# Gate and up weights in groups of 1024 units with 4 KB runs, two buffers for the split activations, and the last unit turned ahead of other products

## The chip, the cores and the metric

The kernel is one program for one core of a Trainium2 chip. Five engines work in it side by side: TensorE (matrix products, with its weight loads), VectorE, ScalarE, GpSimd and SyncE, which here issues nearly all transfers. Each has its own list of instructions, which it works off in order, and semaphores tie the lists together. The metric is the device time of one execution, in microseconds. Lower is better.

## The reference

Two pre-norm layers on 256 tokens of width 1024, in float32, then a final norm. The first is a mixer (gated convolution and spatial gating) and a dense SwiGLU. The second is attention with a window of 128, and a mixture of 8 experts of which each token takes its best 2. The mixture is what the change is about, and two thirds of the time:

```python
def moe_swiglu(xn, router_w, wg, wu, wd):
    logits = jnp.dot(xf, router_w, preferred_element_type=jnp.float32)
    top_vals, top_idx = lax.top_k(logits, TOP_K)
    gates = jax.nn.softmax(top_vals, axis=-1)
...
    def expert_block(args):
        xb, e = args
        return (jax.nn.silu(xb @ wg[e]) * (xb @ wu[e])) @ wd[e]
```

An expert has wg and wu of 1024 x 3584 and wd of 3584 x 1024, 42 MB in float32, so the eight have 352 MB, and each is read once.

## The kernel before

**Split products.** Every weight matrix and every activation is split in two parts, high and low, since TensorE takes the operands of a fast product at reduced precision (fp32r). ScalarE makes the high part of a piece (`w_hi`, a copy that rounds, line 702), VectorE subtracts it from the raw piece and so makes the low part (`low`, line 1116). A product of two split operands is three products: high x high, high x low, low x high (line 1491).

**Blocks.** Each expert is one block of up to 128 tokens. Blocks 0, 2, 4 and 6 are wide: the 128 token slots hold the tokens of one expert, and a piece costs three products for each 128 rows of weights and 512 columns. Blocks 1, 3, 5 and 7 are narrow: the expert has at most 64 tokens, the high part of the gathered tokens stands in slots 0 to 63 and the low part in 64 to 127, so two products do for three (line 1869). The two halves of the result are then added by a product with a folding matrix: ScalarE copies the bank to `fold_in` (lines 812, 821), TensorE multiplies by `fold` (line 1896). In a narrow block six pieces are split for one half of their columns only; the other half is multiplied raw, in float32, by the unsplit tokens (line 1882).

**Pieces.** A block reads its expert in 42 pieces of 1 MB, a tile of 128 partitions x 2048 numbers each. The hidden width of 3584 is cut in 7 units of 512 columns. A unit has two gate pieces and two up pieces (four blocks of 128 rows x 512 columns, so runs of 2048 bytes in memory) and two down pieces (each partition reads two rows of 1024 numbers that follow each other, runs of 8192 bytes). `expert_pieces` gives their order: gate 0, up 0, gate 1, up 1, down 0, gate 2, up 2, down 1, and so on. SyncE issues the transfer of each piece into a ring of 14 slots (`expert_load`) when TensorE has used the piece 14 places earlier (`piece_used`). `w_hi` has 6 slots, so ScalarE can be at most 6 pieces ahead of TensorE.

**Order on the engines.** The order is written out by hand in the three functions named `expert_block`, one for each engine. `AHEAD` is 5: at the start of a block five of its pieces are split already. Within a unit ScalarE and VectorE first split pieces up to five ahead, then do the unit's own work: the turned unit's high and low part (`hidden_hi`, `hidden_lo`), the copy for the fold, the activation, the product of gate and up (`e_a`, line 1398), and the sum of the outputs of the block before (line 1371). `EARLY` says how many pieces of the next block are split ahead of the low part of the block's last unit. TensorE does, for unit j: gate j, turn of the activation of unit j-1 into bank 6, up j, down j-1, with the folds between. Gate and up of even units stand in banks 0 and 1, those of odd units in banks 2 and 3. There is one `e_a`, one `eT_hi` and one `eT_lo`.

**End of a block.** TensorE turns unit 6 (`transpose_hidden`), then the gathered rows of the next block (`turn_rows`, line 1861), then does the two down pieces of unit 6. The rows come by an indirect transfer, which GpSimd issues when VectorE has written `row_of` (line 1411, in unit 5).

Of the kernel before, what the change touches and what calls it, by code (L numbers as in the profile page):

```python
# [25 lines left out]
P = 128  # L26
# [43 lines left out]
EARLY = 3  # L70
# [23 lines left out]
def expert_pieces(j):  # L94

    g = 0 if j == 0 else 6 * j - 2
    d = 6 * j + 8 if j < EU - 1 else EP - 2
    return g, g + 2, d


WHOLE = tuple(expert_pieces(j)[1] + 1 for j in range(EU - 1))
SPLIT_KT = 2


def split_columns(narrow, q):

    return SPLIT_KT * N if narrow and q in WHOLE else PIECE


def build(nc, x, positions, final_norm_g, ev_norm1_g, ev_w_in, ev_conv_w, ev_ln_g, ev_ln_b,  # L110
# [163 lines left out]
    e_a = sb("e_a", [P, N])  # L274
    eT_hi = sb("eT_hi", [P, 4, P], F32R)
    eT_lo = sb("eT_lo", [P, 4, P], F32R)
# [166 lines left out]
    def _(sp):  # L443
# [27 lines left out]
        def expert_load(wait, e, q):  # L471

            for j in range(EU):
                g, up, d = expert_pieces(j)
                for w, first in ((od_exp_wg, g), (od_exp_wu, up)):
                    if first <= q < first + 2:
                        src = w[0][bass.ds(e, 1), (q - first) * 4 * P:(q - first + 1) * 4 * P, N * j:N * j + N]
                        src, nk = src.rearrange("o (k p) n -> p (o k) n", p=P), 4
                if d <= q < d + 2:
                    r0 = N * j + 2 * P * (q - d)  # L480
                    src = od_exp_wd[0][bass.ds(e, 1), r0:r0 + 2 * P, :]
                    src, nk = src.rearrange("o (p k) n -> p (o k) n", p=P), 2
# [104 lines left out]
    def _(act):  # L587
# [160 lines left out]
        def square_half(a, half):  # L748
# [4 lines left out]
            nc.scalar.activation(e_a[:], h[:, a, N * half:N * half + N], ACT.Square,  # L753
# [41 lines left out]
        def hidden_hi(b, j, narrow):  # L795
            w = HALF if narrow else P
            act.wait_ge(e_t, count(b, EU, j + 1))
            nc.scalar.copy(eT_hi[:, :, 0:w], bank[6][:].rearrange("p (k s) -> p k s", k=4)[:, :, 0:w]).then_inc(eT_hi_ready, 1)

        def expert_block(b, narrow, follows):  # L800
# [3 lines left out]
            for j in range(EU):  # L804
                g, up, d = expert_pieces(j)
                expert_his(b, at, min(g + 2 + AHEAD, EP), narrow)
                at = min(g + 2 + AHEAD, EP)
                if j:
                    hidden_hi(b, j - 1, narrow)
                act.wait_ge(piece_used, count(b, EP, FRONT + g + 2))  # L810
                if narrow:
                    nc.scalar.copy(fold_in[:, 0, :], bank[2 * (j % 2)][:]).then_inc(halves_in, 1)
# [1242 lines left out]
```

## Time and profile before

| what | value |
|---|---|
| median of 3 runs | 1293.09 us (1292.77 to 1294.0) |
| the profiled execution | 1290.65 us |
| its span, first to last instruction | 1288.9 us |
| mean granted TensorE clock | 0.992 |
| TensorE busy | 1246.8 us (97%) |
| VectorE busy | 1088.5 us (84%) |
| ScalarE busy | 882.2 us (68%) |
| bytes moved | 422.85 MB |

The expert blocks run from about 380 us to 1275 us. The busy time of TensorE is modelled at the ends of its products, so small gaps do not show in it. A row of a group gives the number of instructions, their busy time and mean, and the idle time of the engine just before them.

### The profile page before, as it was taken

Reading aid. Unit: us, or ns where it says so; the run is one execution under the profiler, and the core shown is the slowest. Engines: PE = TensorE matmul, PEld = TensorE weight load, DVE = VectorE, ACT = ScalarE, POOL = GpSimd, SP = SyncE. Lnnn points to the kernel's source line nnn. Section 1 sums busy time; section 2 is a strip of 40 time slices with the busy share of each in tenths; the row PEclk is TensorE's granted clock in tenths of the full one; section 3 lists DMA queues with packets and bytes.
Section 4 is the critical chain, followed back from the end, with each engine's and each line's share of the span. In section 5 each row is a group of like instructions: output and inputs, shape, how many; then the busy total and the mean of one; then the engine's idle time right before and its main releaser. Section 6 shows DMA issues by size and latency. Waiting matters only on the chain.

```text
span 1288.9 us, 16324 instructions
## 1 busy us (share of the span) xinstructions
PE 1246.8 (97%) x6370; PEld 1023.1 (79%) x6370; DVE 1088.5 (84%) x979; ACT 882.2 (68%) x777; POOL 40.5 (3%) x54
## 2 busy tenths in 40 slices
PE   8999999999999999999999999999999989999995
PEld 7989999987887887777888777788877768887774
DVE  6786555577859997999998899998889998888996
ACT  6354444454457677988767788877679887767894
POOL 0000000000000000002000000200000000000000
PEclk9999999999999999999999999999999989999998
DMA  9757555553079999999999999999999999999992
GB/s 327 262 175 239 196 197 195 192 186 130 1 270 398 397 398 355 400 397 398 398 397 392 395 397 399 395 397 398 389 398 397 400 396 397 397 389 392 397 400 90
DMA packets 181012, 422.85 MB, mean 328 GB/s; under 512 B 8768, under 2 KB 41024, under 8 KB 166592
## 3 DMA queue, kind: packets, MB, share of 16 engines
q1 hardware_dynamic: 178848, 415.83, 86.4%
q0 software_dynamic: 1072, 3.67, 0.9%
q10 hardware_dynamic: 1008, 2.24, 0.5%
q8 instruction: 52, 0.85, 0.3%
q14 instruction: 32, 0.26, 0.1%
HBM read 419.61 MB, written 2.10 MB: 327 GB/s over the span
## 4 chain that ended last, share of the span: by engine, by line
PE 67%; DVE 26%; DMA 3%; issue 2%; ACT 2%; SPq 0%; DVEq 0%; ACTq 0%
PE bank L1491 54%; DVE low L1116 20%; PE bank L1869 6%; DMA ring<-in_od_exp_wu 2%; PE bank L1938 1%; DVE e_a L1398 1%; DVE low L902 1%; DVE h L1371 1%; PE bank L1536 1%; PE bank L1882 1%; DMA ring<-in_ev_w_in 1%; PE bank L1719 1%; DVE eT_hi L1361 1%; ACT w_hi L702 1%; PE bank L1740 1%
## 5 line engine op out<-in xcount | busy, mean ns | idle before, releaser
L1116 DVE TENSOR_TENSOR low<-ring,w_hi 128x2048 fp32r<-128x2048 f32 x336 | 730.5, 2215 | 60.0 <-ACT w_hi L702 59.5
L702 ACT CAST w_hi<-ring 128x2048 fp32r<-128x2048 f32 x336 | 615.0, 1850 | 130.4 <-PE bank L1491 95.8
L1491 PE MATMUL bank<-w_hi,gT_hi 128*128 128x512 f32 x448 | 177.0, 395 | 0.9 <-DVE gT_lo L1354 0.9
L1491 PE MATMUL bank<-low,gT_hi 128*128 128x512 f32 x448 | 176.9, 395 | 0.0
L1491 PE MATMUL bank<-w_hi,gT_lo 128*128 128x512 f32 x448 | 175.7, 392 | 0.0
L1869 PE MATMUL bank<-w_hi,gT_hi 128*128 128x512 f32 x400 | 159.2, 398 | 0.0
L1869 PE MATMUL bank<-low,gT_hi 128*128 128x512 f32 x400 | 157.7, 394 | 0.0
L902 DVE TENSOR_TENSOR low<-ring,w_hi 128x2048 fp32r<-128x2048 f32 x55 | 124.8, 2286 | 15.7 <-ACT w_hi L600 15.5
L1491 PE MATMUL bank<-xT_hi,w_hi 128*128 128x256 f32 x448 | 124.1, 277 | 0.0
L1491 PE MATMUL bank<-xT_lo,w_hi 128*128 128x256 f32 x448 | 123.7, 276 | 0.0
L1491 PE MATMUL bank<-xT_hi,low 128*128 128x256 f32 x448 | 123.7, 276 | 0.0
L600 ACT CAST w_hi<-ring 128x2048 fp32r<-128x2048 f32 x55 | 102.3, 1907 | 6.3 <-DMA ring<-in_ev_w_in 3.5
L1491 PEld LDWEIGHTS bank<-w_hi,gT_hi 128*128 128x128 f32 x448 | 84.3, 188 | 19.1 <-DVE gT_lo L1354 1.1
L1491 PEld LDWEIGHTS bank<-w_hi,gT_lo 128*128 128x128 f32 x448 | 84.2, 188 | 18.7
L1869 PE MATMUL bank<-w_hi,eT_hi 128*128 128x512 f32 x224 | 90.5, 404 | 8.2 <-DVE eT_hi L1361 8.2
L1491 PEld LDWEIGHTS bank<-low,gT_hi 128*128 128x128 f32 x448 | 84.0, 188 | 18.1
L1491 PE MATMUL bank<-w_hi,eT_hi 128*128 128x512 f32 x224 | 88.9, 397 | 6.2 <-DVE eT_lo L1364 6.2
L1869 PE MATMUL bank<-low,eT_hi 128*128 128x512 f32 x224 | 90.1, 402 | 0.0
L1491 PE MATMUL bank<-low,eT_hi 128*128 128x512 f32 x224 | 89.2, 398 | 0.0
L1491 PE MATMUL bank<-w_hi,eT_lo 128*128 128x512 f32 x224 | 88.4, 395 | 0.0
L1869 PEld LDWEIGHTS bank<-low,gT_hi 128*128 128x128 f32 x400 | 75.2, 188 | 16.4
L1869 PEld LDWEIGHTS bank<-w_hi,gT_hi 128*128 128x128 f32 x400 | 75.5, 189 | 15.8
(287 smaller groups left out, 1747.8 us busy)
## 6 DMA issues: line engine op xcount, KB each, us to landing
ring<-in_od_exp_wg SPq DMA_DIRECT2D x112, 1024.0 KB, 14.9
ring<-in_od_exp_wu SPq DMA_DIRECT2D x112, 1024.0 KB, 14.3
ring<-in_od_exp_wd SPq DMA_DIRECT2D x112, 1024.0 KB, 13.8
ring<-in_ev_ffn_wg SPq DMA_DIRECT2D x11, 1024.0 KB, 5.2
ring<-in_ev_ffn_wu SPq DMA_DIRECT2D x11, 1024.0 KB, 5.1
ring<-in_ev_ffn_wd SPq DMA_DIRECT2D x11, 1024.0 KB, 4.8
ring<-in_ev_w_in SPq DMA_DIRECT2D x9, 1024.0 KB, 11.9
ring<-in_od_w_qkv SPq DMA_DIRECT2D x5, 1024.0 KB, 5.1
```

Of the source, the lines that this page charges most:

```text
L600: nc.scalar.copy(w_hi[:, p % SPLITS, :], ring_a[p % RING_A][:]).then_inc(hi_ready, 1)
L702: nc.scalar.copy(w_hi[:, (FRONT + q) % SPLITS, c], ring[q % RING][:, c]).then_inc(hi_ready, 1)
L902: nc.vector.tensor_tensor(low_a[p % RING_A][:], ring_a[p % RING_A][:], w_hi[:, p % SPLITS, :].bitcast(F32), ALU.subtract).then_inc(lo_read ...
L1116: nc.vector.tensor_tensor(low[q % RING][:, c], ring[q % RING][:, c], w_hi[:, (FRONT + q) % SPLITS, c].bitcast(F32), ALU.subtract).then_inc ...
L1361: nc.vector.tensor_tensor(eT_hi[:, :, HALF:P], src[:, :, 0:HALF], eT_hi[:, :, 0:HALF].bitcast(F32), ALU.subtract).then_inc(eT_lo_ready, 1)
L1371: nc.vector.tensor_tensor(hs, hs, dst_bank[:], ALU.add).then_inc(e_added, 1)
L1398: nc.vector.tensor_tensor(e_a[:], e_a[:], bank[2 * (j % 2) + 1][:], ALU.mult).then_inc(e_act, 1)
L1491: ins = mm(dst, fixed, moving, start=start and i == 0, stop=stop and i == 2)
L1536: ins = mm(dst[:, T * c:T * c + T], w[:, k, P * c:P * c + P], t[:, k, :], start=half + c + k + i == 0, stop=k == KT - 1 and i == 2, skip_g ...
L1719: ins = mm(s[:, w * j:w * j + w], qT[:, hq // 2, P * a:P * a + P], kT[:, hq // QPK, hq % 2, 0:w], start=False, stop=j == n - 1)
L1740: ins = mm(o, probsT[:, i % 2, P * c:P * c + P], qkv[:, kt, v0:v0 + HD], start=kt == 0, stop=kt == a)
L1869: ins = mm(dst, t, w[i], start=start and i == 0, stop=stop and i == 1)
```

## The change

The 7 units are put in four groups of two, two, two and one. A gate or up piece of a pair of units is two blocks of 128 rows x 1024 columns, so its runs in memory are 4096 bytes; a group of two units has four gate and four up pieces. In the last group, of one unit, they are as before. The down pieces are as before, in another place in the order (`DOWN`). Gate products of a group stand in banks 0 and 1, up products in banks 2 and 3. `e_a`, `eT_hi` and `eT_lo` have two buffers, while the turned units share bank 6: the turn of a unit waits for the low part of the one before. `EARLY` is 2 in place of 3. The turn of the last unit, and of the next block's rows, stands ahead of the second down piece of unit 5. The rows are asked for in the third group.

```diff
-EARLY = 3
+EARLY = 2
...
-def expert_pieces(j):
-
-    g = 0 if j == 0 else 6 * j - 2
-    d = 6 * j + 8 if j < EU - 1 else EP - 2
-    return g, g + 2, d
...
+GROUPS = ((0, 4, 2), (8, 12, 2), (20, 24, 2), (32, 34, 1))
+DOWN = (16, 18, 28, 30, 36, 38, 40)
...
+WHOLE = tuple(up + i for _, up, units in GROUPS if units == 2 for i in (1, 3))
...
-    e_a = sb("e_a", [P, N])
-    eT_hi = sb("eT_hi", [P, 4, P], F32R)
-    eT_lo = sb("eT_lo", [P, 4, P], F32R)
+    e_a = sb("e_a", [P, 2, N])
+    eT_hi = sb("eT_hi", [P, 2, 4, P], F32R)
+    eT_lo = sb("eT_lo", [P, 2, 4, P], F32R)
...
+                    if first <= q < first + 2 * units:
+                        nk = KT // (2 * units)
+                        src = w[0][bass.ds(e, 1), (q - first) * nk * P:(q - first + 1) * nk * P,
+                                   2 * N * c:2 * N * c + N * units].rearrange("o (k p) n -> p (o k) n", p=P)
...
+            for s, (g, up, units) in enumerate(GROUPS):
+                pieces = 2 * units
+                expert_his(b, at, min(g + pieces + AHEAD, EP), narrow)
+                at = min(g + pieces + AHEAD, EP)
+                if s:
+                    hidden_hi(b, 2 * s - 2, narrow)
+                act.wait_ge(piece_used, count(b, EP, FRONT + g + pieces))
                 if narrow:
-                    nc.scalar.copy(fold_in[:, 0, :], bank[2 * (j % 2)][:]).then_inc(halves_in, 1)
+                    if s:
+                        act.wait_ge(halves_done, count(nb, 2 * EU, 4 * s))
+                    for c in range(units):
+                        nc.scalar.copy(fold_in[:, c, :], bank[c][:]).then_inc(halves_in, 1)
                 else:
-                    nc.scalar.activation(e_a[:], bank[2 * (j % 2)][:], ACT.Silu).then_inc(e_silu, 1)
+                    silu(2 * s)
...
+                past = min(up + pieces + (1 if narrow else 0) + AHEAD, EP)
+                expert_los(b, at, past, narrow)
+                at = past
+                if s < 2:
+                    add_scattered(n, 2 * s + 1, bank[7], 2 * s + 1)
+                for m in units_of(s):
+                    dve.wait_ge(e_silu, count(b, EU, m + 1))
...
         def transpose_hidden(b, j):
             pe.wait_ge(e_act, count(b, EU, j + 1))
+            if j:
+                pe.wait_ge(eT_lo_ready, count(b, EU, j))
...
+                for i in range(pieces):
+                    expert_in(b, up + i, up, units, value, narrow)
+                    if i == units - 1:
+                        if s:
+                            transpose_hidden(b, 2 * s - 1)
+                        if narrow:
+                            fold_halves(nb, 4 * s, gate)
...
+                    expert_down(b, 2 * s - 2, 0, narrow)
+                    if narrow:
+                        fold_halves(nb, 4 * s + units, value)
+                    expert_down(b, 2 * s - 2, 1, narrow)
+                    expert_down(b, 2 * s - 1, 0, narrow)
+                    if s == len(GROUPS) - 1:
+                        transpose_hidden(b, EU - 1)
+                        if follows is not None and by_rows(later(b)):
+                            turn_rows(later(b), follows == "narrow")
...
+                    expert_down(b, 2 * s - 1, 1, narrow)
```

TensorE at the end of the wide block 2, before: the last product of the second down piece of unit 5, the turn of unit 6 (line 1938), the turn of the next rows (line 1861), and the first product of the down pieces of unit 6.

```order
L1491 MATMUL bank<-low,eT_hi 128x512
L1938 MATMUL bank<-ident,e_a 128x128 [waits e_act]
L1938 MATMUL bank<-ident,e_a 128x128 x3
L1861 MATMUL bank<-ident,xn 128x64 [waits rows_landed3]
L1861 MATMUL bank<-ident,xn 128x64 x7
L1491 MATMUL bank<-w_hi,eT_hi 128x512 [waits lo_ready,eT_lo_ready]
```

The same place after (lines 1513, 1963 and 1883 for 1491, 1938 and 1861), from the last product of the first down piece of unit 5 on.

```order
L1513 MATMUL bank<-low,eT_hi 128x512
L1963 MATMUL bank<-ident,e_a 128x128 [waits eT_lo_ready,e_act]
L1963 MATMUL bank<-ident,e_a 128x128 x3
L1883 MATMUL bank<-ident,xn 128x64 [waits rows_landed3]
L1883 MATMUL bank<-ident,xn 128x64 x7
L1513 MATMUL bank<-w_hi,eT_hi 128x512 [waits lo_ready]
```

After, the turns stand between the first and the second down piece of unit 5: the product behind them waits for its own piece alone, no more for the low part of unit 6.

VectorE in the last third of the narrow block 3, before, from the product of unit 5 on: low parts (line 1116), low parts of turned units (line 1361), the product of gate and up (line 1398), the low part of the next tokens (line 1354).

```order
L1398 TENSOR_TENSOR e_a<-e_a,bank 128x512 [waits halves_done,e_silu]
L1410 COPY gate_slot<-bank 128x1 [waits located]
L1411 CAST row_of<-bank 128x1
L1116 TENSOR_TENSOR low<-ring,w_hi 128x2048 [waits hi_ready] x4
L1361 TENSOR_TENSOR eT_hi<-bank,eT_hi 128x4x64 [waits eT_hi_ready]
L1116 TENSOR_TENSOR low<-ring,w_hi 128x2048 [waits hi_ready]
L1398 TENSOR_TENSOR e_a<-e_a,bank 128x512 [waits halves_done,e_silu]
L1116 TENSOR_TENSOR low<-ring,w_hi 128x2048 [waits hi_ready] x2
L1361 TENSOR_TENSOR eT_hi<-bank,eT_hi 128x4x64 [waits eT_hi_ready]
L1116 TENSOR_TENSOR low<-ring,w_hi 128x2048 [waits hi_ready]
L1354 TENSOR_TENSOR gT_lo<-bank,gT_hi 128x512 [waits gT_hi_ready] x2
```

The same after, from the products of units 4 and 5 on (lines 1431, 1131, 1377 and 1369 for 1398, 1116, 1361 and 1354).

```order
L1431 TENSOR_TENSOR e_a<-e_a,bank 128x512 [waits halves_done,e_silu] x2
L1434 COPY gate_slot<-bank 128x1 [waits located]
L1435 CAST row_of<-bank 128x1
L1131 TENSOR_TENSOR low<-ring,w_hi 128x2048 [waits hi_ready] x5
L1377 TENSOR_TENSOR eT_hi<-bank,eT_hi 128x4x64 [waits eT_hi_ready]
L1131 TENSOR_TENSOR low<-ring,w_hi 128x2048 [waits hi_ready]
L1377 TENSOR_TENSOR eT_hi<-bank,eT_hi 128x4x64 [waits eT_hi_ready]
L1131 TENSOR_TENSOR low<-ring,w_hi 128x2048 [waits hi_ready] x2
L1431 TENSOR_TENSOR e_a<-e_a,bank 128x512 [waits halves_done,e_silu]
L1131 TENSOR_TENSOR low<-ring,w_hi 128x2048 [waits hi_ready] x2
L1377 TENSOR_TENSOR eT_hi<-bank,eT_hi 128x4x64 [waits eT_hi_ready]
L1369 TENSOR_TENSOR gT_lo<-bank,gT_hi 128x512 [waits gT_hi_ready] x2
```

The split of unit 4 now stands behind five low parts, with those of units 4, 5 and 6 still to come. Between the product of unit 6 and its split there are two low parts, before and after.

## Rows read from the trace of the kernel before

**Rows 1.** The page's slices: GB/s in 40 equal slices of the span.

```profile
GB/s 327 262 175 239 196 197 195 192 186 130 1 270 398 397 398 355 400 397 398 398 397 392 395 397 399 395 397 398 389 398 397 400 396 397 397 389 392 397 400 90
```

**Rows 2.** The chain that ended last, by engine.

```profile
PE 67%; DVE 26%; DMA 3%; issue 2%; ACT 2%; SPq 0%; DVEq 0%; ACTq 0%
```

**Rows 3.** Stretches: length, busy time (count) of each engine, clock, DMA, GB/s.

```profile
605.00:827.00 222.00, 217.63 (x954) 170.41 (x953) 206.55 (x141) 175.59 (x136) 12.07 (x2) 1.00 1.04 397
827.00:1055.00 228.00, 221.79 (x958) 173.26 (x957) 209.55 (x141) 179.13 (x137) 5.45 (x2) 0.99 1.04 396
```

**Rows 4.** TensorE in time: turns of rows, start and length [idle before].

```profile
497.60 0.71 PE L1861 MATMUL bank<-ident,xn 64*128 64x64 f32 x8
...
600.05 1.09 PE L1861 MATMUL bank<-ident,xn 128*128 128x128 f32 x8 [1.94 <-DMA xn<-token_rows,row_of]
...
721.57 0.71 PE L1861 MATMUL bank<-ident,xn 64*128 64x64 f32 x8
...
822.30 1.09 PE L1861 MATMUL bank<-ident,xn 128*128 128x128 f32 x8 [1.91 <-DMA xn<-token_rows,row_of]
...
943.83 0.71 PE L1861 MATMUL bank<-ident,xn 64*128 64x64 f32 x8
...
1045.33 1.04 PE L1861 MATMUL bank<-ident,xn 128*128 128x128 f32 x8
...
1171.30 0.71 PE L1861 MATMUL bank<-ident,xn 64*128 64x64 f32 x8
```

**Rows 5.** The chain in time: raw products (narrow block), 48 products (wide block).

```profile
1009.27 1.86 PE bank L1882 x4
...
1055.09 11.00 PE bank L1491 x48
```

**Rows 6.** Stretches, columns as in 3: the narrow block 3.

```profile
732.50:823.60 91.10, 88.18 (x371) 64.11 (x370) 90.59 (x64) 81.59 (x70) 9.36 (x1) 1.00 1.04 398
```

**Rows 7.** VectorE in time, one unit of the narrow block 3.

```profile
760.08 4.49 DVE L1116 TENSOR_TENSOR low<-ring,w_hi 128x2048 fp32r<-128x2048 f32 x2
...
765.67 7.83 DVE L1116 TENSOR_TENSOR low<-ring,w_hi 128x1024 fp32r<-128x1024 f32 x4
773.42 0.42 DVE L1361 TENSOR_TENSOR eT_hi<-bank,eT_hi 128x256 fp32r<-128x256 f32 x1
773.75 4.49 DVE L1116 TENSOR_TENSOR low<-ring,w_hi 128x2048 fp32r<-128x2048 f32 x2
```

**Rows 8.** End of the third pair: ScalarE, TensorE in time, and stretches.

```profile
1046.86 1.90 ACT L702 CAST w_hi<-ring 128x2048 fp32r<-128x2048 f32 x1 [1.09 <-DMA ring<-in_od_exp_wu]
...
1049.55 0.55 PE L1869 MATMUL bank<-w_hi,eT_hi 128*128 128x512 f32 x1 [3.18 <-DVE eT_hi L1361]
...
1040.00:1045.00 5.00, 5.00 (x18) 3.98 (x17) 3.77 (x3) 3.76 (x4) 0.00 (x0) 0.70 1.06 388
...
1050.00:1055.00 5.00, 5.00 (x17) 3.93 (x16) 5.00 (x4) 3.63 (x3) 0.00 (x0) 0.67 1.05 388
```

**Rows 9.** Stretches: gate and up pieces, then twice with down pieces.

```profile
665.00:670.00 5.00, 5.00 (x23) 4.06 (x23) 5.00 (x5) 2.82 (x3) 0.00 (x0) 1.00 1.05 387
670.00:675.00 5.00, 5.00 (x25) 4.10 (x24) 4.03 (x3) 3.27 (x2) 0.00 (x0) 1.00 1.06 420
...
800.00:805.00 5.00, 5.00 (x18) 2.81 (x17) 5.00 (x4) 4.39 (x5) 0.00 (x0) 1.00 1.03 424
```

**Rows 10.** End of the first wide block: TensorE in time, and a stretch.

```profile
499.71 0.50 PE L1491 MATMUL bank<-w_hi,eT_hi 128*128 128x512 f32 x1 [1.40 <-DVE eT_lo L1364]
...
500.00:505.00 5.00, 5.00 (x16) 3.91 (x16) 1.54 (x2) 2.24 (x4) 0.00 (x0) 0.66 0.86 321
```

**Rows 11.** ScalarE in time, narrow block 3: high parts, a fold copy, high parts.

```profile
730.75 3.71 ACT L702 CAST w_hi<-ring 128x2048 fp32r<-128x2048 f32 x2
734.36 0.59 ACT L812 CAST fold_in<-bank 128x512 fp32r<-128x512 f32 x1
734.83 2.86 ACT L702 CAST w_hi<-ring 128x1024 fp32r<-128x1024 f32 x2
```

**Rows 12.** TensorE in time: the last down products of the last block.

```profile
1270.63 0.50 PE L1869 MATMUL bank<-w_hi,eT_hi 128*128 128x512 f32 x1 [0.92 <-DVE eT_hi L1361]
```

More of the change, by code:

```diff
@@ L824, in expert_block @@
+                expert_his(b, at, min(up + pieces + AHEAD, EP), narrow)
+                at = min(up + pieces + AHEAD, EP)
+                if narrow:
+                    act.wait_ge(piece_used, count(b, EP, FRONT + up + pieces))
+                    for c in range(units):
+                        nc.scalar.copy(fold_in[:, c, :], bank[units + c][:]).then_inc(halves_in, 1)
             expert_his(b, at, EP, narrow)
@@ L1412, in expert_block @@
             expert_los(b, at, EP, narrow)
-            early = EARLY - 1 if narrow else EARLY
             if follows is not None:
-                expert_los(later(b), 0, early, follows == "narrow")
+                expert_los(later(b), 0, EARLY, follows == "narrow")
             hidden_lo(b, EU - 1, narrow)
             if follows is not None:
-                expert_los(later(b), early, EARLY, follows == "narrow")
                 gathered_lo(later(b), follows == "narrow")
@@ L1893, in fold_halves @@
-        def fold_halves(nb, j, i, dst):
-            pe.wait_ge(halves_in, count(nb, 2 * EU, 2 * j + i + 1))
-            mm(dst[:], fold[:], fold_in[:, i, :], start=False, stop=True, skip_group_check=True).then_inc(halves_done, 1)
+            for kk in range(nk):
+                k = nk * (q - first) + kk
+                for c in range(units):
+                    col = slice(N * c, N * c + N)
+                    if narrow and q in WHOLE and kk == nk - 1:
+                        raw = ring[q % RING][:].rearrange("p (k n) -> p k n", k=nk)
+                        ins = mm(dst[c][0:HALF, :], gT_whole[:, k, :], raw[:, kk, col], start=False, stop=True,
+                                 skip_group_check=True)
+                        continue
+                    w = (hi_of(q, nk)[:, kk, col], lo(FRONT + q, nk)[:, kk, col])
+                    if narrow:
+                        ins = both_halves(dst[c][:], w, gT_hi[:, k, :], k == 0, True)
+                    else:
+                        ins = mm3(dst[c][:], True, w, (gT_hi[:, k, :], gT_lo[:, k, :]), k == 0, k == KT - 1)
@@ L1898, in expert_down, with fold_halves @@
+            ins.then_inc(piece_used, 1)
+        def fold_halves(nb, first, dst):
+            for c in range(len(dst)):
+                pe.wait_ge(halves_in, count(nb, 2 * EU, first + c + 1))
+                mm(dst[c][:], fold[:], fold_in[:, c, :], start=False, stop=True,
+                   skip_group_check=True).then_inc(halves_done, 1)
         def expert_down(b, j, i, narrow):
-            q = expert_pieces(j)[2] + i
+            q = DOWN[j] + i
             if i == 0:
@@ L1974, in expert_block @@
+                if s == 2 and by_rows(later(b)):
                     pe.wait_ge(pickT_ready, count(b, 1, 1))
```

217 lines of the change are left out of this document (96 added, 121 removed).

## The prediction

> **What bounds the kernel now.** I read the slices of the page first. From slice 13 on the transfers move 390 to 400 GB/s with hardly a pause [rows 1]: these are the eight expert blocks, whose 336 pieces of 1 MB pass through a ring of 14 slots. Yet the chain that ended last is 67% TensorE, 26% VectorE and 3% DMA [rows 2]. Both can be true where three engines need nearly the same time, and the busy times say so: in 222 us, one wide and one narrow block, TensorE is busy 217.6, VectorE 206.6, and the DMA engines all the time [rows 3].
>
> Next the turning points, at which TensorE turns the rows of the next block [rows 4]. Wide blocks end at 497.60, 721.57, 943.83 and 1171.30, narrow ones at 600.05, 822.30 and 1045.33. So the last three wide blocks take 121.52, 121.53 and 125.97 us, the narrow ones 102.45, 100.73 and 101.50.
>
> A wide block is bound by TensorE: 48 products in a row take 11.00 us, 0.229 each [rows 5]; a piece is 12 of them, 2.75 us, 40 pieces 110, two pieces of the block before 3.7, and turns, scatters and picks bring it to about 120.
>
> A narrow block is bound by VectorE: of the 91.1 us from 732.5 it is busy 90.6 [rows 6]. One unit shows the pattern [rows 7]: two low parts from 760.08 with product and sum to 765.67, then three low parts and one of half size in 7.75, and the split of the turned unit. A full one is 2.20 (4.49 for two, which overlap by their ends), so the half one is 1.15, product and sum 1.19 together, the split 0.33: 13.67 us per unit. TensorE needs for the same unit five pieces of 8 products (1.84 each), a half piece (0.92, and 1.86 for its four raw products [rows 5]), folds, scatter and turn: 13.3 us.
>
> DMA comes third: the 84 pieces of a pair are 88.08 MB, at 397 GB/s 221.9 us, while the two blocks consume them in 121.5 + 100.7 = 222.2. The ring is full at the start and loses a little in each pair. In the third it is empty: ScalarE waits for one landing after the other, up to 1046.86, TensorE stands still for 3.18 us, and its granted clock is 0.70 and 0.67 (between its levels of 1.2 and 2.4 GHz) in two stretches of 5 us [rows 8].
>
> **The change: longer runs.** Gate and up pieces get runs of 4096 bytes instead of 2048; down pieces keep 8192. In stretches with gate and up pieces DMA moves 387 GB/s, in those with a pair of down pieces 420 to 424 [rows 9]. I take a time per byte of which one part falls with the run's length: it falls by 1/387 - 1/422 = 0.000214 from 2 to 8 KB, which is three quarters of the part, so the part is 0.000286 at 2 KB and 0.000143 at 4: 1/(0.002584 - 0.000143) = 410 GB/s. The bounds are 387 (no gain) and 422 (as 8 KB). A pair has 56 such pieces, 58.7 MB: 151.7 us become 143.2, and the floor of a pair about 213 us. The ring never empties again. What this is worth is not 8.5 us a pair, but what starvation costs now: 125.97 - 121.52 = 4.5 us in the last wide block and 101.50 - 100.73 = 0.8 in the narrow one before it, **-5.3 us**. Late next are VectorE in narrow and TensorE in wide blocks, and their work stays.
>
> The Trainium skill, in "DMA: Bandwidth & Descriptors", section Specifications, says that line rate is reached from 512 bytes per transfer on. By that the longer runs would bring nothing. The trace speaks against it, as 387 and 422 stand side by side.
>
> **The change: the early turn.** Before, at the end of a wide block, TensorE turns the last unit and the rows and then waits 1.40 us for the low part, in each of four blocks [rows 10]. After, a down piece of 2.75 us lies between, which covers ScalarE's split (0.48) and VectorE's (0.60). But the narrow block that follows is VectorE's. Count from the end of the third last down piece: before, that is 721.57 less the turn (0.39) and a piece, 718.4, and VectorE is free for its sixth piece at 732.4, 14.0 us later. After, I reckon 13.3 us, with a full piece done in place of a half one: 0.7 + 1.05 = 1.7 us at most reach VectorE. At the end of a narrow block nothing is won: the last split still stands behind two low parts of the next block. Its gathered rows are asked for a group earlier, which takes a wait of 1.9 us away [rows 4], but a wait for that split stood right behind it.
>
> **The change: groups of two units.** The number of products, of low parts (36 full, 6 half), folds and copies stays; their order moves. I followed a narrow block, piece by piece, from that same zero, with ScalarE at 1.80 us a high part and 0.48 a copy or activation [rows 11]. A high part starts at the earliest when TensorE is six pieces behind. The last gate piece of the second group (11) is used at 35.2. ScalarE then has high part 16 ready (35.1), splits the turned unit at 36.0, makes two fold copies in a row (37.0, before: one) and has high part 17 at 38.8; VectorE is free at 38.0. There are three such places: 0.9, 0.5 and, at the last unit, 0.7 us, 2.1 in all, which eats the 1.7. Bounds per narrow block: none of these waits, -1.7, or a high part late by one copy more in each of the three, +1.5. I take 0.
>
> One wait is new and long. The turn of unit 5 waits until unit 4 is split, as both use one bank, and on VectorE that split stands behind five full low parts. The products of the third group end at 80.6; 5 x 2.20 + 0.33 more is 91.9. TensorE has used piece 30 at 79.3 and 34 at 87.1: it stands still for **4.8 us** in each narrow block. Queued behind it are the last unit's fold and up piece, the down pieces, and, through the used counts, the high parts. VectorE meanwhile makes low parts, so the stall costs nothing by itself. It may through the clock: 3.18 us of idleness were followed by 0.67 over 5 us, that is 5 x 0.33 = 1.65 us of TensorE's work; idle times of 1.4 to 1.9 were followed by a lower clock two times in seven. At low clock the last up piece, its copy and the last high part come later, and the block's end by about 1.6 us. Bounds 0 and 4 x 1.6 = 6.4; I take half, **+3.2 us**.
>
> The first narrow block took 102.45 for 100.73 us: after the 1.40 of idleness the clock was 0.66 over 5 us [rows 10]. This idleness goes, **-1.7 us**. In the tail 0.92 us of waiting before the last down products [rows 12] are partly covered by the down piece, **-0.3 us**.
>
> **Sum.** -5.3 - 1.7 - 0.3 + 0 + 3.2 = -4.1 us against the profiled execution of 1290.65 us (span 1288.9): 1286.6. The median of the runs lies 2.44 us above it. Their work is the same, so the gap can only be more waiting and low clock, of which some goes; I give back one: 1293.09 - 4.1 - 1.0 = **1288.0 us**.
>
> **Rivals.** (1) *The runs change nothing*: DMA stays at 387 GB/s, a pair needs its 222 us and the 5.3 stay: 1293.09 + 1.2 = 1294. Against it is that 2 and 8 KB differ [rows 9]; for it, that no row shows 4 KB at full load. This is the outcome by the rule of the Trainium skill above. 0.12.
> (2) *Slower, a ring of waits in narrow blocks*: high parts wait for used pieces, TensorE for VectorE's split, VectorE for high parts. After the 4.8 us stall TensorE has used nothing for the time of two high parts, so VectorE runs dry. It decides from a narrow block of 100.73 + 7.3/4 = 102.6 us on. With 3 us of waits and 1.6 of clock in each: 4 x 4.6 - 7.3 = +11, 1304; with half of that excess 1297. For it: VectorE has no slack there [rows 6]. Against: it has five low parts to do during the stall. 0.19.
> (3) *The stall lowers the clock each time*: 1293.09 - 7.3 + 6.4 - 1 = 1291. 0.17.
> (4) *No stall hurts and the early turn brings its 1.7 each time*: 1293.09 - 7.3 - 4 x 1.7 - 1 = 1278. 0.10. My forecast with its surroundings, 1282 to 1290.5: 0.42.
>
> **Chances.** 0.2%, 2.6 us, is about what a measurement can tell from no change. Faster (below 1290.5): my forecast, (4) and a part of (3) and (2), 0.56. Within: most of (3), (1), a part of (2), 0.25. Slower (over 1295.7): the rest of (2) and of (1), 0.19. The range, 1279 to 1298, takes in (1), (3), nearly all of (4) and the nearer half of (2).
>
> **What would show it.** Right: stretches of gate and up pieces at about 410 GB/s; DMA below full in stretches where the ring is full; the last wide block at 121.5 us; no waits for landings in the third pair; a stall of 4 to 5 us of TensorE before the turn of unit 5 in narrow blocks, with VectorE busy. Wrong: 387 GB/s as before; narrow blocks over 102.6 us with VectorE waiting for high parts; or narrow blocks below 99.

## The result and the profile after

| | before | after |
|---|---|---|
| median, runs side by side on one chip | 1292.93 us (14 runs) | 1296.13 us (14 runs) |
| profiled span | 1288.9 us | 1293.3 us |
| mean granted clock | 0.992 | 0.987 |
| three narrow blocks | 102.45, 100.73, 101.50 us | 102.60, 102.95, 103.45 us |
| three wide blocks | 121.52, 121.53, 125.97 us | 121.58, 121.56, 121.59 us |

The ratio of after to before is 1.0023, with a 95% interval of 1.0013 to 1.0032. The change makes the kernel 0.23% slower; 0.4% faster was forecast. The time lies in the stated range of 1279 to 1298 us, but on the other side of no change. Blocks are measured as in [rows 4], from turn to turn. In the chain that ended last VectorE has 18% and DMA 1%, where it was 26% and 3% [rows 2]. Two lines of the page, the slices of GB/s [rows 1] and the landing of a gate piece (count, size, microseconds from issue):

```profile
GB/s 327 260 175 237 196 196 195 195 184 126 1 288 413 406 382 367 414 408 409 412 399 359 378 414 407 409 413 400 366 372 414 407 409 413 385 363 374 414 337 52
ring<-in_od_exp_wg SPq DMA_DIRECT2D x112, 1024.0 KB, 9.3
```

The rate is 407 to 414 GB/s where before stood 390 to 400, and a gate piece lands 9.3 us after its issue, where it took 14.9. The dips to 359 to 385 lie late in the wide blocks and at the start of the narrow ones (680 to 700 and 720 to 730 us, for one): a wide block uses its 42 pieces in 121.6 us, which is 362 GB/s, less than the transfers can bring, so the ring fills up and they wait for TensorE.

TensorE in time: the first product after each long wait [microseconds, released by], and the turns of rows that end the blocks.

```profile
495.97 0.71 PE L1883 MATMUL bank<-ident,xn 64*128 64x64 f32 x8
588.45 1.10 PE L1963 MATMUL bank<-ident,e_a 128*128 128x128 f32 x4 [4.18 <-DVE eT_hi L1377]
598.57 1.04 PE L1883 MATMUL bank<-ident,xn 128*128 128x128 f32 x8
720.15 0.71 PE L1883 MATMUL bank<-ident,xn 64*128 64x64 f32 x8
812.62 0.81 PE L1963 MATMUL bank<-ident,e_a 128*128 128x128 f32 x4 [4.18 <-DVE eT_hi L1377]
823.10 1.04 PE L1883 MATMUL bank<-ident,xn 128*128 128x128 f32 x8
944.66 0.71 PE L1883 MATMUL bank<-ident,xn 64*128 64x64 f32 x8
1037.14 1.10 PE L1963 MATMUL bank<-ident,e_a 128*128 128x128 f32 x4 [4.18 <-DVE eT_hi L1377]
1048.11 1.04 PE L1883 MATMUL bank<-ident,xn 128*128 128x128 f32 x8
1169.70 0.71 PE L1883 MATMUL bank<-ident,xn 64*128 64x64 f32 x8
1261.59 1.10 PE L1963 MATMUL bank<-ident,e_a 128*128 128x128 f32 x4 [4.03 <-DVE eT_hi L1377]
```

Each wait over 4 us is the turn of unit 5 behind the split of unit 4. Around it, stretches (columns as in [rows 3], clock third from the right): two stretches of gate and up pieces in a wide block, then those at and behind the stalls of the second to fourth narrow block.

```profile
610.00:615.00 5.00, 5.00 (x24) 4.10 (x23) 5.00 (x5) 3.54 (x3) 0.00 (x0) 1.00 1.02 407
640.00:645.00 5.00, 5.00 (x25) 4.16 (x24) 3.73 (x3) 3.88 (x4) 0.00 (x0) 1.00 1.03 410
...
810.00:815.00 5.00, 2.38 (x9) 2.02 (x10) 5.00 (x4) 1.48 (x3) 2.97 (x1) 0.81 1.03 412
815.00:820.00 5.00, 5.00 (x20) 4.02 (x19) 2.85 (x3) 4.25 (x4) 0.00 (x0) 0.85 1.03 410
1035.00:1040.00 5.00, 2.86 (x9) 2.50 (x10) 4.52 (x4) 1.68 (x3) 2.48 (x1) 0.50 1.03 410
1040.00:1045.00 5.00, 5.00 (x19) 3.95 (x19) 2.82 (x2) 4.03 (x4) 0.00 (x0) 0.82 1.03 408
1265.00:1270.00 5.00, 5.00 (x19) 3.97 (x18) 3.31 (x2) 2.92 (x3) 0.00 (x0) 0.79 0.04 5
```

TensorE's clock is below full behind every stall, and VectorE, busy all through the stall, is not behind it: it does 2.8 us of work in the 5 that follow. VectorE and ScalarE in time, the second narrow block of the table:

```profile
801.05 11.09 DVE L1131 TENSOR_TENSOR low<-ring,w_hi 128x2048 fp32r<-128x2048 f32 x5
812.06 0.42 DVE L1377 TENSOR_TENSOR eT_hi<-bank,eT_hi 128x256 fp32r<-128x256 f32 x1
812.39 2.28 DVE L1131 TENSOR_TENSOR low<-ring,w_hi 128x2048 fp32r<-128x2048 f32 x1
814.59 0.42 DVE L1377 TENSOR_TENSOR eT_hi<-bank,eT_hi 128x256 fp32r<-128x256 f32 x1
816.31 2.29 DVE L1131 TENSOR_TENSOR low<-ring,w_hi 128x2048 fp32r<-128x2048 f32 x1 [1.30 <-ACT w_hi L703]
819.46 2.29 DVE L1131 TENSOR_TENSOR low<-ring,w_hi 128x2048 fp32r<-128x2048 f32 x1 [0.85 <-ACT w_hi L703]
...
807.37 1.91 ACT L703 CAST w_hi<-ring 128x2048 fp32r<-128x2048 f32 x1
813.47 0.37 ACT L799 CAST eT_hi<-bank 128x256 fp32r<-128x256 f32 x1 [4.18 <-PE bank L1963]
813.90 0.60 ACT L804 ACTIVATE e_a<-bank 128x512 f32<-128x512 f32 x1
814.39 1.89 ACT L703 CAST w_hi<-ring 128x2048 fp32r<-128x2048 f32 x1
```

ScalarE stands still as long as TensorE does: its next instruction is the high part of unit 5, which waits for the very turn that is stalled. So no high part is made between 809.3 and 814.39. VectorE lives on the two it has, and then waits 1.30 and 0.85 us for the next. The waits of ScalarE for the landings of expert pieces (9.2 us in all for up, 6.5 for down and 3.6 for gate pieces before) are down to one of 3.5 us, at the very first gate piece.

### The profile page after: what moved, and what is told of

Read it like the earlier page. It is cut to its first block, busy times and chain, and to the rows that moved or that the text cites. A ratio compares the mean times of both kernels' runs of the same rounds, so it can differ in the third digit from the quotient of the medians.

```text
span 1293.3 us, 16364 instructions
## 1 busy us (share of the span) xinstructions
PE 1249.9 (97%) x6366; PEld 1027.9 (79%) x6370; DVE 1089.0 (84%) x979; ACT 880.4 (68%) x777; POOL 53.8 (4%) x54
## 3 DMA queue, kind: packets, MB, share of 16 engines
q10 hardware_dynamic: 1008, 2.24, 0.6%
## 4 chain that ended last, share of the span: by engine, by line
PE 75%; DVE 18%; issue 3%; ACT 2%; DMA 1%; SPq 0%; DVEq 0%; ACTq 0%
PE bank L1513 55%; DVE low L1131 13%; PE bank L1891 11%; PE bank L1904 2%; PE bank L1963 2%; ACT w_hi L703 1%; DVE e_a L1431 1%; DVE low L917 1%; PE bank L1558 1%; DMA ring<-in_ev_w_in 1%; PE bank L1741 1%; PE bank L1918 1%; PE bank L1969 1%; PE bank L1970 0%; DVE h L1387 0%
## 5 line engine op out<-in xcount | busy, mean ns | idle before, releaser
L1513 PE MATMUL bank<-low,eT_hi 128*128 128x512 f32 x224 | 88.3, 394 | 0.0
L1891 PE MATMUL bank<-low,eT_hi 128*128 128x512 f32 x224 | 88.2, 394 | 0.0
```

Of the source, the lines that this page charges most:

```text
L1513: ins = mm(dst, fixed, moving, start=start and i == 0, stop=stop and i == 2)
L1891: ins = mm(dst, t, w[i], start=start and i == 0, stop=stop and i == 1, skip_group_check=True)
```

## The experiments

Two questions were open. First, what makes the narrow blocks 103 us long: the low clock behind the stall, the dry spell of VectorE, or the groups' late high parts? The theory was the stall, with both of its effects; the rival was the groups. Second, do the longer runs bring anything, or only the order? All ratios are to the kernel before, run in the same session on the same chip. Lines of code are told by their function, since edits shift the numbers.

**e1_split_early**: the split of unit 4 on VectorE stands behind three low parts instead of five. Nothing else moves.

```diff
             for s, (g, up, units) in enumerate(GROUPS):
...
-                expert_los(b, at, min(g + pieces + AHEAD, EP), narrow)
-                at = min(g + pieces + AHEAD, EP)
+                held = 2 if narrow and s == 3 else 0
+                expert_los(b, at, min(g + pieces + AHEAD, EP) - held, narrow)
+                at = min(g + pieces + AHEAD, EP) - held
                 if s:
                     hidden_lo(b, 2 * s - 2, narrow)
+                expert_los(b, at, at + held, narrow)
+                at += held
```

> The changed kernel, with one thing moved on VectorE: in the last group of a narrow block the split of unit 4 stands behind three low parts instead of five. Theory A (the split's place holds TensorE for 4.18 us, and its lower clock and VectorE's dry time of 2.15 us after it come from that): the stall falls below 1 us, the clock stays at full, narrow blocks fall from 102.6-103.4 to about 100.5 us, and with the tail's 3 us this is 8 to 10 us less than the changed kernel: about 1287 us. Theory B (the order of the groups as such, ScalarE's copies in pairs, costs the time; the stall is only idleness of an engine that is not the bound): the stall goes and the time stays within 2 us of 1296.

Measured: 1288.13 us (1286.09 to 1290.39, 8 runs), ratio 0.996 (0.9947 to 0.9973). The stall is gone and the three narrow blocks take 100.50 us each. TensorE in time:

```profile
809.48 0.65 PE L1966 MATMUL bank<-ident,e_a 128*128 128x128 f32 x4
...
821.26 0.74 PE L1966 MATMUL bank<-ident,e_a 128*128 128x128 f32 x4 [2.88 <-DVE e_a L1434]
```

The stretches of the second narrow block and of the five microseconds where after has a stall:

```profile
721.34:821.84 100.50, 97.52 (x413) 71.76 (x413) 96.07 (x70) 87.63 (x76) 7.17 (x1) 1.00 1.01 401
810.00:815.00 5.00, 5.00 (x24) 4.09 (x23) 5.00 (x3) 5.00 (x6) 0.00 (x0) 1.00 1.03 410
```

TensorE still stands still once per narrow block, for 2.88 us, ahead of the turn of unit 6. At that place VectorE has the block's last low parts and the product to make, and sets the block's end. This idleness is not free either: the wide blocks behind it take 121.66, 121.98 and 121.98 us, up to 0.4 more than in after. The late high parts of the groups are untouched by this edit, and a narrow block is yet no longer than the 100.73 us of before: as the cause of the growth the rival falls. Two places of an instruction list were worth 8.0 us (1296.13 to 1288.13; by the ratios 8.1).

**e2_filler**: the stall stays, but TensorE is given products to do in it, whose result nobody reads.

```diff
+                        if narrow and s == 3:
+                            for f in range(18):
+                                mm(bank[3][:], gT_hi[:, 0, :], gT_hi[:, 0:4, :], start=True, stop=True)
                         if s:
                             transpose_hidden(b, 2 * s - 1)
```

> The changed kernel, with 18 products of 0.229 us whose result nobody reads put on TensorE where it stands still for 4.18 us in narrow blocks. The wait stays, the idleness goes. Theory A in its clock form (the lower clock after the stall makes the loss): the clock stays at full after the stall, each narrow block and the tail get 1.6 us shorter, 6.5 in all, about 1290 us. Theory A in its wait form (VectorE runs dry as high parts were not started during the stall, whatever the clock): less than 3 us, 1293 to 1295. Theory B: no change, 1296.

Measured: 1290.58 us (1289.81 to 1293.33, 12 runs), ratio 0.9982 (0.9972 to 0.9993). Narrow blocks take 101.74, 101.74 and 101.75 us. TensorE, then VectorE in time:

```profile
810.45 4.27 PE L2019 MATMUL bank<-gT_hi 128*128 128x512 f32 x18
814.79 0.72 PE L1963 MATMUL bank<-ident,e_a 128*128 128x128 f32 x4
...
818.24 4.58 DVE L1131 TENSOR_TENSOR low<-ring,w_hi 128x2048 fp32r<-128x2048 f32 x2 [1.06 <-ACT w_hi L703]
```

The stretch of the stall:

```profile
810.00:815.00 5.00, 4.93 (x23) 3.80 (x22) 5.00 (x4) 1.46 (x1) 5.00 (x1) 1.00 1.03 411
```

The turn comes as late as with the stall, but the clock stays at full. This parts the two effects: 103.0 (the mean of after) - 101.74 = 1.3 us of a narrow block were the clock, and 101.74 - 100.50 = 1.2 what the late turn costs at full clock. In the tail, from the last turn of rows to the end, the clock weighs more: 123.60 us in after, 121.32 here, 121.71 in e1. By the ratios the products nobody reads win back 5.3 of the 8.1 us.

Both effects reach the block's length by one way, the waits of VectorE for high parts. For the second narrow block of the table its busy time and its waits add up to the length within 0.02 us:

| kernel | length | VectorE busy | waits, start of block | waits, groups | waits behind the stall |
|---|---|---|---|---|---|
| before | 100.73 | 96.85 | 3.57 | 0 (0.32 for a fold) | no stall |
| after | 102.95 | 96.39 | 2.24 | 2.18 | 2.15 |
| e2_filler | 101.74 | 96.26 | 2.24 | 2.18 | 1.06 |
| e1_split_early | 100.50 | 96.07 | 2.25 | 2.18 | none |

In the other two narrow blocks of after the dry spell is 1.81 and 2.66 us, in e2 it is 1.06 each time. So half of the dry spell of after is itself due to the clock: the slower TensorE is late with what ScalarE waits for, and the high parts come later still.

**e6_before_4k**: the kernel before, with gate and up pieces of the first six units read as 256 rows x 1024 columns, in runs of 4096 bytes. The numbers land in other places than the products expect, so the outputs mean nothing; the work and its order are those of before.

```diff
+                        if j < EU - 1:
+                            r0 = 2 * P * (2 * (j % 2) + q - first)
+                            src = w[0][bass.ds(e, 1), r0:r0 + 2 * P, 2 * N * (j // 2):2 * N * (j // 2) + 2 * N]
+                            src, nk = src.rearrange("o (k p) n -> p (o k) n", p=P), 2
```

> The kernel before, with only the runs changed: gate and up pieces of units 0 to 5 are read as 256 rows x 1024 columns (runs of 4096 bytes) into the same slots in the same order, every byte of the weights once. The blocks of columns are then not those that the products mean, so the experts' outputs are not the reference's; the work is the same. If the longer runs bring what the prediction says: gate and up stretches at 408 to 412 GB/s, no waits for landings at the third pair, the last wide block at 121.5 us in place of 126, 4 to 6 us less than before: 1287 to 1289. If longer runs bring nothing: 387 GB/s and 1293.

Measured: 1291.26 us (1287.88 to 1295.69, 12 runs), ratio 0.9986 (0.9973 to 0.9999). The rate is 406 to 414 GB/s and the waits for landings are gone, yet only 2.0 us come of it, where 4 to 6 were expected. The last wide block falls from 125.97 to 122.93 us, but the narrow ones take 101.16, 102.75 and 102.27: what DMA no longer holds up, the waits for the last split and for the gathered rows hold up. TensorE waits 2.38, 2.39 and 3.46 us for the gathered rows and 1.35 to 1.40 us for each split; behind three of these seven waits the clock is low (0.66 at 600:605, and the two below), behind the other four it is 1.00. Before, the 1.40 us at the end of the first wide block had a low clock behind it and here the 1.35 us at that place had none, so the shorter first narrow block is in part chance. TensorE in time, at the end of a narrow block:

```profile
1049.50 0.76 PE L1865 MATMUL bank<-ident,xn 128*128 128x128 f32 x5 [3.46 <-DMA xn<-token_rows,row_of]
```

Two stretches behind such waits, the first behind a wait for the split at 725.49:

```profile
725.00:730.00 5.00, 4.51 (x13) 3.55 (x14) 2.32 (x4) 1.65 (x3) 0.00 (x0) 0.67 0.72 287
1050.00:1055.00 5.00, 5.00 (x20) 4.05 (x19) 4.55 (x4) 4.18 (x4) 0.00 (x0) 0.66 1.04 418
```

**e5_late_turn**: the turns of the last unit and of the next rows stand behind both down pieces of unit 5 again.

```diff
                     expert_down(b, 2 * s - 1, 0, narrow)
+                    expert_down(b, 2 * s - 1, 1, narrow)
                     if s == len(GROUPS) - 1:
                         transpose_hidden(b, EU - 1)
...
-                    expert_down(b, 2 * s - 1, 1, narrow)
```

> The changed kernel with the last unit (and the next rows) turned at the end again, behind both down pieces of unit 5. By the prediction the early turn takes 1.40 us from TensorE at the end of each of four wide blocks, of which VectorE gets up to 1.7 with EARLY = 2: undone, the 1.40 us waits are back and the time is 2 to 6 us more, 1298 to 1302. Rival, from the tail of the changed kernel and of the first experiment, where TensorE stands still ahead of the early turn with a down piece behind it: in narrow blocks the early turn loses what it wins in wide ones, and the time is the same within 1.5 us, with a tail shorter by about 0.7 us.

Measured: 1301.29 us (1299.96 to 1302.29, 6 runs), ratio 1.0061 (1.0044 to 1.0078): 5.2 us over after (by the ratios 4.9). So the early turn does bring time, and less than the 6.8 (4 x 1.7) that the prediction set as its most. It does not lie where the prediction put it: narrow blocks take 102.95, 102.74 and 102.74 us, as after, and wide ones 122.50, 122.66 and 122.72, 1.0 more. The waits of TensorE for the last split come back with 0.8 us each, not with 1.40. VectorE waits four times for the high part of the last wide unit, 2.3 us each, ahead of its low parts for the next block.

**e7_both**: e1, with one high part made ahead of the pair of fold copies, and the routing's `weigh_experts` moved behind the products of the first group.

```diff
+                    expert_his(b, at, at + 1, narrow)
+                    at += 1
                     for c in range(units):
                         nc.scalar.copy(fold_in[:, c, :], bank[c][:]).then_inc(halves_in, 1)
...
-                if first and s == 0:
-                    weigh_experts()
...
                     nc.vector.tensor_tensor(e_a[:, m % 2], e_a[:, m % 2], bank[units + m % 2][:], ALU.mult).then_inc(e_act, 1)
+                if first and s == 0:
+                    weigh_experts()
```

> The first experiment and two more moves: in groups of a narrow block ScalarE makes one more high part ahead of the pair of fold copies, and in the first block VectorE weighs the experts after the products of the first group instead of ahead of the sums. Theory A with the prediction's reckoning (0.9 us late high part in the second group, 1.5 us of TensorE waiting at 404 us in the first block): 2 to 4 us less than the first experiment, 1283 to 1285. If the fold copies are then late for TensorE instead: no gain or up to 2 us more than the first experiment.

Measured: 1286.76 us (1284.96 to 1290.99, 5 runs), ratio 0.9948 (0.9932 to 0.9965). The median is 1.4 us below that of e1, but the intervals of the two overlap, and the trace shows no gain from either move. Narrow blocks stay at 100.50, 100.50 and 100.63 us, because the edit did not do what it was made for: it split the waits for high parts up and left their sum. In the second narrow block of the table they were 0.26, 0.27, 0.88 and 0.77 us in e1, 2.18 in all; here they are 2.13:

```profile
746.44 5.69 DVE L1133 TENSOR_TENSOR low<-ring,w_hi 128x2048 fp32r<-128x2048 f32 x3 [0.29 <-ACT w_hi L703]
757.53 2.29 DVE L1133 TENSOR_TENSOR low<-ring,w_hi 128x2048 fp32r<-128x2048 f32 x1 [0.28 <-ACT w_hi L703]
762.83 2.29 DVE L1133 TENSOR_TENSOR low<-ring,w_hi 128x2048 fp32r<-128x2048 f32 x1 [0.47 <-ACT w_hi L703]
766.37 4.49 DVE L1133 TENSOR_TENSOR low<-ring,w_hi 128x2048 fp32r<-128x2048 f32 x2 [0.32 <-ACT w_hi L703]
771.63 2.29 DVE L1133 TENSOR_TENSOR low<-ring,w_hi 128x2048 fp32r<-128x2048 f32 x1 [0.77 <-ACT w_hi L703]
```

With 2.24 us at the start of the block and 96.14 us of work the length is again 100.5. The other move was aimed at a wait of TensorE in the first block of after, behind the routing work. The first row shows it in after, the second what stands in e7:

```profile
404.10 0.47 PE L1969 MATMUL bank<-ey_hi,pickT 128*128 128x512 f32 x1 [1.51 <-DVE h L1387]
...
431.24 0.49 PE L1974 MATMUL bank<-ey_hi,pickT 128*128 128x512 f32 x1 [1.41 <-DVE h L1389]
```

The wait at 404 is gone, and one of nearly the same length has come a group later.

**e8_three**: e7, and in the last block alone, which no block follows, the turn of unit 6 stands behind both down pieces of unit 5.

```diff
+                    if s == len(GROUPS) - 1 and follows is None:
+                        expert_down(b, 2 * s - 1, 1, narrow)
                     if s == len(GROUPS) - 1:
                         transpose_hidden(b, EU - 1)
...
-                    expert_down(b, 2 * s - 1, 1, narrow)
+                    if s < len(GROUPS) - 1 or follows is not None:
+                        expert_down(b, 2 * s - 1, 1, narrow)
```

> The fourth kernel of the first set (split of unit 4 behind three low parts, a high part ahead of the fold copies, weighing later) and, in the last block alone, the turn of unit 6 behind both down pieces of unit 5. If the 2.88 us of TensorE waiting ahead of that turn cost the tail a down piece: 0.7 to 1.5 us less than without, about 1285.5. If the tail is set by the split alone: no difference, 1286.8.

Measured: 1282.84 us (1282.43 to 1287.69, 6 runs), ratio 0.9922 (0.9906 to 0.9939), the lowest median of this study. From the last turn of rows to the end it takes 119.62 us; e7 took 121.70, e1 121.71 and after 123.60. In e1 and e7 TensorE had waited there for the product of gate and up, 2.88 and 2.44 us, with a down piece queued behind the wait. So 2.1 us are shown, more than the 0.7 to 1.5 expected; the ratios say 3.4, and the rest has no cause shown, as the intervals of e7 and e8 meet. Early pays for the last unit's turn where a block follows (e5), and in this order it costs where none does. In e5, where the stall is there too, the late turn made no shorter tail: 121.8 us from a turn that stands 2.75 us later.

**e3_two_2k and e4_two_4k**: each piece of after in two transfers, once with runs of 2048 and once of 4096 bytes for gate and up; down pieces were cut in two halves of 64 partitions in both.

```diff
+            for i in range(2):
+                if not gate_or_up:
+                    part = (slice(HALF * i, HALF * i + HALF), slice(0, 2), slice(0, D))
```

> The changed kernel with the runs undone: each piece comes in two transfers, a gate or up piece of a pair of units as two halves of 512 columns (runs of 2048 bytes), a down piece as two halves of the partitions (runs of 8192 bytes). Order and work are those of the changed kernel. Theory R (2048-byte runs move 387 GB/s, and the ring runs empty as in the kernel before): DMA 395 to 398 GB/s over a pair, waits for landings late in the third pair, 2 to 5 us more than its twin with 4096 bytes. Rival (the groups of four pieces, not the runs, decide; or 387 comes from the number of transfers): as its twin within 1 us.

> The twin: the changed kernel with each piece in two transfers too, but a gate or up piece as two blocks of 128 rows x 1024 columns (runs of 4096 bytes). Expected as the changed kernel: 1296 us within 2, gate and up stretches at 408 to 412 GB/s. If two transfers a piece cost by themselves, it shows here, and the twins differ by the runs alone.

Measured: 1625.51 us (1621.67 to 1654.44, 5 runs, ratio 1.2542) and 1632.21 us (4 runs, spread from 1599.84 to 1638.20, so that the two times can't be compared). Neither theory had such a time in it: the way the down pieces were cut drowned the question. The group of ScalarE's high parts in e3, with its idle time and who ended most of it:

```profile
L712 ACT CAST w_hi<-ring 128x2048 fp32r<-128x2048 f32 x336 | 618.1, 1845 | 508.3 <-DMA ring<-in_od_exp_wd 231.4
```

A stretch of down pieces in e3:

```profile
605.00:610.00 5.00, 0.00 (x0) 0.00 (x0) 1.22 (x1) 2.06 (x2) 0.00 (x0) 0.56 0.98 245
```

The 16 DMA engines are busy all the time and move 245 GB/s. In stretches of gate and up pieces, on 128 partitions, e3 has 379 to 388 and e4 has 406 to 412, so the rates already part by the length of the runs; the times say nothing of it. So the pair was made again, with down pieces left whole.

**e9_two_2k_gu and e10_two_4k_gu**: e8, with gate and up pieces of the pair groups in two transfers of 512 KB, cut by columns (runs of 2048 bytes) or by rows (4096).

```diff
+            for i in range(2 if paired(q) else 0):
+                part = (slice(0, P), slice(0, 2), slice(N * i, N * i + N)) if True else (slice(0, P), slice(i, i + 1), slice(0, 2 * N))
```

This is e9; e10 has `False` in the place of `True`.

> e8_three with each gate and up piece of the three pair groups fetched in two transfers of 512 KB, one for each half of its columns: runs of 2048 bytes again, all 128 partitions; down pieces in one transfer as they were. If the length of the runs sets the rate: 384 to 395 GB/s in stretches of gate and up pieces (before: 387; after: 410), so the pieces of a pair of blocks take 84 x 1048576 bytes at some 400 GB/s = 220 us against the 222.4 us that the order of e8_three needs (100.5 + 121.9); the supply and the order are nearly even, and the span grows by some 1 to 4 us over e8_three (1282.8), mostly in the wide blocks. If the runs bring nothing by themselves (the rival of the prediction), this kernel and e10_two_4k_gu are the same within 0.1%.

> As e9_two_2k_gu, with the two transfers of a piece cut by its rows of 128 instead: as many transfers of the same size, runs of 4096 bytes. If the run length sets the rate: 405 to 412 GB/s in stretches of gate and up pieces, and the time of e8_three within 1 us (1282.8). If it is the number of transfers and not the run length that counts, it has the rate and the time of e9_two_2k_gu.

Measured: 1293.68 us (1291.89 to 1298.51, 11 runs), ratio 1.0007 (0.9992 to 1.0022), for short runs; 1283.62 us (1283.01 to 1286.23, 5 runs), ratio 0.9919 (0.9902 to 0.9935), for long ones. The same order of work, the same number and size of transfers: the length of the runs alone is worth 10.1 us. Stretches of gate and up pieces of e9, then of e10:

```profile
605.00:610.00 5.00, 5.00 (x23) 4.08 (x23) 5.00 (x4) 5.00 (x5) 0.00 (x0) 1.00 1.05 387
```

```profile
605.00:610.00 5.00, 5.00 (x23) 4.12 (x22) 5.00 (x3) 5.00 (x5) 0.00 (x0) 1.00 1.03 410
```

I had expected 1 to 4 us for e9, counting the supply against the need of a pair. A starved ring was dearer than that. ScalarE waits for landings, and from there on TensorE and the clock follow; e9's third narrow block takes 105.75 us and its tail 124.00. ScalarE, then TensorE in time in that block:

```profile
1031.18 1.90 ACT L716 CAST w_hi<-ring 128x2048 fp32r<-128x2048 f32 x1 [0.91 <-DMA ring<-in_od_exp_wd]
...
1033.95 1.10 PE L1981 MATMUL bank<-ident,e_a 128*128 128x128 f32 x4 [3.06 <-DVE eT_hi L1392]
1037.11 0.80 PE L1936 MATMUL bank<-fold_in,fold 128*128 128x512 f32 x1 [2.06 <-ACT fold_in L836]
```

Two stretches there:

```profile
1035.00:1040.00 5.00, 2.94 (x8) 2.31 (x8) 5.00 (x3) 4.39 (x5) 0.00 (x0) 0.50 1.02 396
1040.00:1045.00 5.00, 5.00 (x17) 3.92 (x16) 4.16 (x4) 3.52 (x4) 0.00 (x0) 0.68 1.05 388
```

Neither half of the change stands by itself: runs without the order (e6) bring 2.0 us, the mended order with short runs (e9) nothing, both together (e8, e10) 10 to 11.

## Why the prediction was wrong

The span grew by 1293.3 - 1288.9 = 4.4 us, where the sum had said -4.1. Its terms against the traces, in us:

| term | predicted | measured | from |
|---|---|---|---|
| landings in the third pair | -5.3 | -5.4 | last wide block -4.4, third narrow 101.50 to 100.50 without the stall (e1) |
| first narrow block | -1.7 | -1.95 | 102.45 to 100.50 (e1) |
| groups and early turn, other blocks | 0 | -0.1 | 100.73 to 100.50 (e1), wide blocks +0.05 each |
| the stall, four times | +3.2 | +9.4 | 2.10, 2.45, 2.95 (after less e1), tail 123.60 to 121.71 |
| the tail without the stall | -0.3 | +1.4 | 120.35 to 121.71 |
| first wide block | 0 | +1.1 | end at 495.97 against 494.85 |

(The turn stands one down piece, 2.75 us, earlier than before; 120.35 and 494.85 are the figures of before brought to that place.) The right-hand column adds up to the +4.4.

**The step that failed** is the cost of the stall. Its place, its cause and nearly its length were as forecast: 4.18 us where 4.8 was reckoned. Wrong was "VectorE meanwhile makes low parts, so the stall costs nothing by itself". That looked at the queue of VectorE and not at that of ScalarE, where the high part of the turned unit waits for the stalled turn, so that no weights are split during the stall. VectorE uses up its store of high parts and is dry behind it, for 1.81, 2.15 and 2.66 us in the three narrow blocks of the table; 1.2 us of each block are there at full clock too (e2 less e1). And the clock, of whose 1.6 us I took half, fell in all four blocks, for 0.9, 1.2 and 1.7 us in these three and 2.3 in the tail (after less e2). Together the stall cost 9.4 us where the sum had 3.2; without it (e1) the change is a gain of 0.4%. So rivals (2) and (3) came true together: the narrow blocks, 103.0 us on average, lie just over the 102.6 at which (2) was said to decide. The times given for (2), 1297 to 1304, were too high, since it put 3 us of waits and 1.6 of clock on every block, 4.6 in all, where 2.1 to 2.95 came.

**The longer runs** went as forecast, against rival (1): 407 to 412 GB/s where 410 stood, no waits in the third pair, the last wide block at 121.59 us. (The 56 pieces of the floor are 48, as the last unit of each block keeps its 2048 bytes; the floor of a pair is then about 214 us in place of 213, which changes nothing.) The rule of the Trainium skill ("DMA: Bandwidth & Descriptors", Specifications), that line rate is reached from 512 bytes on, isn't borne out here: 387 GB/s at 2 KB and 410 at 4 KB with the same transfers (e9, e10). What the sum didn't see is that this saving is tied to the order.

**The groups** delay high parts by 0.26, 0.27, 0.88 and 0.77 us of VectorE's time in the second narrow block, 2.2 in all for the 2.1 reckoned. Against this the waits at the start of the block fall from 3.57 to 2.24 us, a wait of 0.32 for a fold is gone, and VectorE has 0.5 to 0.8 us less to do between the two turns: the cancelling that the prediction took as 0 came as -0.23 (100.73 before to 100.50 in e1). e5 shows that the early turn is worth having, but its gain lies in the wide blocks.

**The tail** was told by one wait of 0.92 us. The turn of unit 6 was moved past a down piece there too, but no next block profits; TensorE waits 2.88 us for the product of gate and up with that piece queued behind (e1), and the clock is 0.67 behind it. **The first block** has the 1.51 us wait at 404.10 of a sum behind `weigh_experts`, which the prediction didn't follow. It can't be called the cause of the +1.1: from the first turn of rows to the end of the first wide block it is 137.0 us before (brought to the same place), 138.0 after and still 138.1 in e7, where that wait is gone and another has come. What makes the +1.1 stays open. **The gap** between median and profiled span fell from 4.0 (1292.93 - 1288.9) to 2.8 us, for which 1.0 had been given back; a gap between a median and one profiled execution is partly chance.

Still open is what a narrow block would take without the waits for high parts, 4.4 us of its 100.50 in e1 and e7: VectorE has no other wait there, and no run took these away.

## What to carry to other kernels

Price a stall by all the queues that stop with it, not by the engine that is named: an engine that still works through the stall can starve right behind it, when its supplier waits for the same event. A faster transfer is worth what the order can take: measure it with the order mended, and test the halves of a change both alone and together before dropping the whole. Add up the busy time and the waits of the engine that bounds a stretch: when they make its length, they are the list of what there is to win, and they tell whether an edit removed a wait or only moved it. Moving an instruction earlier pays where something follows that needs it, and costs where nothing does.

## What the runs showed of the hardware

- Each idle time of 4.03 to 4.18 us of TensorE in after was followed by a granted clock of 0.79 to 0.87 in the next whole stretch of five microseconds (4 of 4). Idle times of 2.88 us in e1 were followed by a low clock in two places of four (0.68 in 1045:1050, 0.67 in 1265:1270, but 1.00 in 600:605 and 820:825), and those of 1.35 to 1.40 us in e6 in one of four (0.67 in 725:730). The stall filled with products that nobody reads (e2) kept it at 1.00.
- Down pieces fetched as two transfers of 512 KB over 64 partitions each: 204 to 245 GB/s in stretches of such transfers, with the DMA engines busy throughout (e3). Transfers of 512 KB over 128 partitions: 387 to 410 (e9, e10).
- With transfers of the same size, runs of 2048 bytes give 387 GB/s and runs of 4096 bytes 410; stretches with down pieces whole, with runs of 8192, have 420 to 424 [rows 9].
